# One queue for rows and modulation slices, and the second gate folded into the expert outputs

**Trace summary.** One profiled execution on the slowest core, in us unless ns is written; L12 is line 12 of the kernel. 1 busy time (PEld: TensorE's weight loads), 2 busy tenths in 40 slices (PEclk: granted clock), 3 DMA queues, 4 the chain that ended last, 5 costly groups with the idle time before them and its releaser, 6 DMA issues. The chain is left out here.

```text
span 1013.4 us, 11938 instructions
## 1 busy us (share of the span) xinstructions
PE 913.2 (90%) x4619; PEld 689.4 (68%) x4619; DVE 517.3 (51%) x649; ACT 413.7 (41%) x572; POOL 129.0 (13%) x103
## 2 busy tenths in 40 slices
PE   2799999999996999888999845999999999999775
PEld 2588889999984555447888724767676767676432
DVE  4753232232325666435656464665656565646048
ACT  4621111111104666503243231766666666656123
POOL 0000000000003910000111002112121212231100
PEclk9899999999996999989999975999999999999978
DMA  9425446311002300011121175799999999997194
GB/s 373 198 109 189 149 182 228 107 42 42 2 1 87 104 1 2 25 46 63 63 83 62 42 302 184 270 366 377 378 354 366 361 369 362 367 362 287 72 379 182
DMA packets 39026, 190.91 MB, mean 188 GB/s; under 512 B 9654, under 2 KB 10806, under 8 KB 23992
## 3 DMA queue, kind: packets, MB, share of 16 engines
q1 hardware_dynamic: 28556, 166.56, 43.6%
q0 software_dynamic: 9216, 18.89, 5.0%
q10 hardware_dynamic: 1200, 4.72, 1.2%
HBM read 178.48 MB, written 26.35 MB: 202 GB/s over the span
## 5 line engine op out<-in xcount | busy, mean ns | idle before, releaser
L1581 DVE TENSOR_TENSOR gu_lo<-w_gu,gu_hi 128x2048 fp32r<-128x2048 f32 x64 | 146.3, 2290 | 115.0 <-ACT gu_hi L1480 114.9
L550 PE MATMUL PS<-h_hi,w_hi 128*128 128x384 f32 x432 | 148.2, 343 | 5.4 <-DVE h_lo L413 5.4
L552 PE MATMUL PS<-h_lo,w_hi 128*128 128x384 f32 x432 | 145.2, 336 | 0.0
L554 PE MATMUL PS<-h_hi,w_lo 128*128 128x384 f32 x432 | 145.1, 336 | 0.0
L1480 ACT ACTIVATE gu_hi<-w_gu 128x2048 fp32r<-128x2048 f32 x64 | 122.0, 1908 | 23.3 <-DMA w_gu<-in_w_gu 23.2
L1767 PE MATMUL PS<-gu_hi,xT_hi 128*128 128x512 f32 x256 | 115.9, 453 | 2.5 <-DVE xT_lo L1587 2.5
L1800 PE MATMUL PS<-w_d,aT 128*128 128x512 f32 x256 | 115.3, 593 | 1.2 <-ACT aT L1500 1.2
L1769 PE MATMUL PS<-gu_hi,xT_lo 128*128 128x512 f32 x256 | 101.8, 398 | 0.0
L1768 PE MATMUL PS<-gu_lo,xT_hi 128*128 128x512 f32 x256 | 101.5, 396 | 0.0
L550 PEld LDWEIGHTS PS<-h_hi,w_hi 128*128 128x128 f32 x432 | 81.7, 189 | 14.2 <-issue 11.0
L552 PEld LDWEIGHTS PS<-h_lo,w_hi 128*128 128x128 f32 x432 | 81.8, 189 | 1.0 <-issue 1.0
(11 more groups left out here) (191 smaller groups left out, 1371.6 us busy)
## 6 DMA issues: line engine op xcount, KB each, us to landing
w_gu<-in_w_gu SPq DMA_DIRECT2D x64, 1024.0 KB, 10.0
w_d<-in_w_down SPq DMA_DIRECT2D x32, 1024.0 KB, 10.2
wm<-in_w_mod SPq DMA_DIRECT2D x10, 2048.0 KB, 8.0
w_raw<-in_w_in SPq DMA_DIRECT2D x18, 512.0 KB, 8.7
yt<-y_rows SPq DMA_DIRECT2D x9, 1024.0 KB, 13.4
xt<-in_x_all SPq DMA_DIRECT2D x9, 512.0 KB, 3.3
h_rows<-h SPq DMA_DIRECT2D x9, 512.0 KB, 2.6
y_all<-yt SPq DMA_DIRECT2D x9, 512.0 KB, 2.7
```

What stands on the lines that cost most here:

```text
L550: pe.matmul(o, w_hi[b][:, k, :], h_hi[:, k, tok], start=k == 0, stop=False)
L552: pe.matmul(o, w_hi[b][:, k, :], h_lo[:, k, tok], start=False, stop=False)
L554: last = pe.matmul(o, w_lo[b][:, k, :], h_hi[:, k, tok], start=False, stop=k == KD - 1)
L1581: dve.tensor_tensor(gu_lo[:, n % 3, h, :], w_gu[:, n % 3, h, :], raw(gu_hi[:, n % 2, h, :]), ALU.subtract).then_inc(s_lo, 1)
```

**Timings so far.**

| what | value |
|---|---|
| time, median of 3 runs | 1015.23 us (1015.1 to 1015.82) |
| the profiled execution: its own time, its span | 1015.25 us, 1013.4 us |
| busy over the span: TensorE / VectorE / ScalarE | 90% / 51% / 41% |
| 0 to 25 us: TensorE busy, DMA busy share, GB/s | 6.11 us, 0.94, 372 |
| 25 to 50 us: TensorE busy, DMA busy share, GB/s | 18.73 us, 0.50, 206 |
| 780 to 860 us (experts): TensorE / VectorE / ScalarE busy | 80.00 / 47.24 / 50.09 us |
| 950 to 1013 us (end): TensorE / VectorE busy | 41.07 / 34.22 us |
| load of one tile's expert rows, 1024 KB: median from issue to landing | 13.4 us |

**Task.**

```python
def trunk_layer(x, cvec, ...):
    sh1, sc1, g1, sh2, sc2, g2 = adaln(cvec, w_mod, b_mod)   # silu(cvec) @ w_mod + b_mod
    h = rmsnorm(x, norm1_g) * (1 + sc1) + sh1
    q, k, v, bg, cg, xin = project(h, w_in)
    attn, conv = ...
    x = x + g1 * (concat(rmsnorm(attn), rmsnorm(conv)) @ w_o)
    h2 = rmsnorm(x, norm2_g) * (1 + sc2) + sh2
    x = x + g2 * hier_moe(h2, ...)     # 32 experts, each token goes to 2 of them
    return x, k, v
y = rmsnorm(trunk_layer(x), final_g)
```

**Modification.** Two parts. First, x is stored in HBM by partition (`x_all` is 128 x 9 x 1024), its three loads move from ScalarE's queue to SyncE's, and they alternate there with the first two modulation slices. Second, g2 is multiplied into each expert's result: VectorE builds a mix of the two g2 rows for each expert (`blend`; `of_ctx` is 1 for a row of a context token) and multiplies it with the result in PSUM (`out`), which ScalarE copied before. The last stage then has no multiplication with g2; for tiles 0 and 4 VectorE also forms the sum of the two expert rows, and TensorE forms it for the other seven.

```diff
                     sp.dma_start(craw[:], a["cvec"]).then_inc(s_cvec, 16)
+                    rows_in(0)
                     sp.dma_start(ident[:], a["ident"]).then_inc(s_ident, 16)
+                    rows_in(1)
                     first_slice(0)
+                    rows_in(2)
                     first_slice(1)
...
-                    for part, size in enumerate([2, 3, 4]):
-                        first = [0, 2, 5][part]
-                        act.dma_start(xs[:, first:first + size, :],
-                                      a["x_all"][first * P:(first + size) * P, :].rearrange(
-                                          "(t p) n -> p t n", p=P)).then_inc(s_xload[part], 16)
...
-                        sp.dma_start(xt[b][:], a["x_all"][ds(t * P, P), :]).then_inc(s_xt[b], 16)
+                        sp.dma_start(xt[b][:], a["x_all"][:, t, :] if isinstance(t, int) else
+                                     a["x_all"][:, ds(t, 1), :].rearrange("p a n -> p (a n)")).then_inc(s_xt[b], 16)
...
-                    def out(n):
-                        act.wait_ge(s_down, n + 1)
...
-                        act.activation(halves(yrows[:, n % 2, :]), PS[:, 5:7, :], ACT.Copy
-                                       ).then_inc(s_y, 1)
...
+                    def blend(n):
+                        if n >= 2:
+                            dve.wait_ge(s_out[n % 2], 16 * (n // 2))
+                        dve.scalar_tensor_tensor(yrows[:, n % 2, :], g2row[:, 1, :], of_ctx[:, n:n + 1],
+                                                 g2row[:, 0, :], ALU.mult, ALU.add
+                                                 ).then_inc(s_blend, 1)
+
+                    def out(n):
+                        dve.wait_ge(s_blend, n + 1)
+                        dve.wait_ge(s_down, n + 1)
+                        dve.tensor_tensor(halves(yrows[:, n % 2, :]), PS[:, 5:7, :],
+                                          halves(yrows[:, n % 2, :]), ALU.mult).then_inc(s_y, 1)
...
                     for n in range(NE):
+                        if n >= 2:
+                            out(n - 2)
                         if n + 1 < NE:
                             low(n + 1, 1)
                         if n + 2 < NE:
...
                         product(n)
                         if n + 2 < NE:
                             xlow(n + 2)
+                        if n >= 1:
+                            blend(n - 1)
+                    out(NE - 2)
+                    blend(NE - 1)
+                    out(NE - 1)
...
                     def combine(t):
-                        dve.wait_ge(s_sum, t + 1)
-                        dve.tensor_tensor(halves(yt[:, t, 0, :]), PS[:, 2 * (t % 4):2 * (t % 4) + 2, :],
-                                          halves(g2row[:, t // NB, :]), ALU.mult).then_inc(s_g2, 1)
-                        dve.wait_ge(s_g2, t + 1)
-                        x = yt[:, t, 0, :].rearrange("p (k n) -> p k n", k=KD)
-                        dve.tensor_tensor(x, x, cat[:, :, t * P:(t + 1) * P], ALU.add
+                        x, first = yt[:, t, 0, :].rearrange("p (k n) -> p k n", k=KD), None
+                        if t in DVE_SUMS:
+                            dve.wait_ge(s_yt[t], 16)
+                            dve.tensor_tensor(yt[:, t, 0, :], yt[:, t, 0, :], yt[:, t, 1, :],
+                                              ALU.add).then_inc(s_dsum, 1)
+                            dve.wait_ge(s_dsum, DVE_SUMS.index(t) + 1)
+                            first = x
+                        else:
+                            dve.wait_ge(s_sum, PE_SUMS.index(t) + 1)
+                            first = PS[:, 2 * (t % 4):2 * (t % 4) + 2, :].rearrange(
+                                "p a (k n) -> p (a k) n", n=P)
+                        dve.tensor_tensor(x, first, cat[:, :, t * P:(t + 1) * P], ALU.add
                                           ).then_inc(s_x3, 1)
...
                     pe.wait_ge(s_y, NE)
-                    for t in range(NT):
+                    for t in PE_SUMS:
                         pe.wait_ge(s_yt[t], 16)
                         if t >= 4:
-                            pe.wait_ge(s_g2, t - 3)
+                            pe.wait_ge(s_x3, t - 3)
```

More of the change, by code:

```diff
@@ L235, in later_slice, with rows_in @@
                         sp.dma_start(wm[:], a["w_mod"][m + 4]).then_inc(s_wmb, 16)
+                    def rows_in(part):
+                        tiles_in = slice([0, 2, 5][part], [2, 5, 9][part])
+                        sp.dma_start(xs[:, tiles_in, :], a["x_all"][:, tiles_in, :]
+                                     ).then_inc(s_xload[part], 16)
                     sp.dma_start(craw[:], a["cvec"]).then_inc(s_cvec, 16)
+                    rows_in(0)
                     sp.dma_start(ident[:], a["ident"]).then_inc(s_ident, 16)
+                    rows_in(1)
                     first_slice(0)
+                    rows_in(2)
                     first_slice(1)
@@ L1279, in build @@
         s_yt = [sem(f"s_yt{t}") for t in range(NT)]
-        s_g2 = sem("s_g2")
         s_sum = sem("s_sum")
+        s_dsum = sem("s_dsum")
+        s_blend = sem("s_blend")
         s_x3 = sem("s_x3")
@@ L1288, in build @@
         LAP = (NE + 2) // 3
+        DVE_SUMS = (0, 4)
+        PE_SUMS = [t for t in range(NT) if t not in DVE_SUMS]
         HALF = KD // 2 * 2 * FE
@@ L1324, in build @@
             gtab = sb6("gtab", [P, NE])
+            of_ctx = sb6("of_ctx", [P, NE])
+            octx = sb6("octx", [P, 1])
             empty = sb6("empty", [P, NE])
@@ L1414, in _ @@
                     pool.memset(xrows[:, 2, TOPK * NT * P - 2 * D:], 0.0).then_inc(s_xclear, 1)
-                    pool.wait_ge(s_tab, 3)
+                    pool.wait_ge(s_tab, 4)
                     def gather(n):
@@ L1448, in one_round @@
                     def one_round(r):
-                        pool.wait_ge(s_tab, 3 * r + 6)
+                        pool.wait_ge(s_tab, 4 * r + 8)
                         pool.sem_inc(s_pass, 1)
@@ L1502, in turned @@
                                        ).then_inc(s_aT, 1)
-                    def out(n):
-                        act.wait_ge(s_down, n + 1)
-                        if n >= 2:
-                            act.wait_ge(s_out[n % 2], 16 * (n // 2))
-                        act.activation(halves(yrows[:, n % 2, :]), PS[:, 5:7, :], ACT.Copy
-                                       ).then_inc(s_y, 1)
                     act.wait_ge(s_rdve, 1)
@@ L1515, in _ @@
                     act.activation(ex[:], v1[:], ACT.Exp).then_inc(s_rexp, 1)
[L1516 to L1519, removed]
+                    act.wait_ge(s_row7, 1)
+                    act.activation(halves(g2row[:, 0, :]), PS[:, 3:5, :], ACT.Copy
+                                   ).then_inc(s_row7out, 1)
                     high(0, 1)
@@ L1525, in _ @@
                     for n in range(NE):
-                        if n >= 2:
-                            out(n - 2)
                         if n >= 1:
@@ L1535, in _ @@
                             high(n + 2, 1)
-                    out(NE - 2)
                     turned(NE - 1)
-                    out(NE - 1)
                     def one_round(r):
@@ L1552, in one_expert @@
                                 "p (c n) -> p c n", c=FC), ACT.Copy).then_inc(s_aT, 1)
-                            act.wait_ge(s_down, NE + m + 1)
-                            act.activation(halves(yrows[:, 0, :]), PS[:, 5:7, :], ACT.Copy
-                                           ).then_inc(s_y, 1)
                         each_expert(act, r, one_expert)
@@ L1672, in read_table @@
                                                  ALU.add).then_inc(s_tab, 1)
-                        dve.wait_ge(s_tab, 3 * done - 2)
+                        dve.wait_ge(s_tab, 4 * done - 3)
                         dve.tensor_scalar(tabg[:], tab[:], 1, None, ALU.logical_shift_right
@@ L1676, in read_table @@
                         dve.tensor_copy(gtab[:], PS[:, 7, NE:2 * NE]).then_inc(s_tab, 1)
+                        dve.tensor_scalar(of_ctx[:], PS[:, 7, 0:NE], float(TOPK * N_LAT), None,
+                                          ALU.is_gt).then_inc(s_tab, 1)
                     read_table(1)
+                    dve.wait_ge(s_row7, 2)
+                    dve.wait_ge(s_row7out, 1)
+                    dve.tensor_tensor(halves(g2row[:, 1, :]), PS[:, 5:7, :], halves(g2row[:, 0, :]),
+                                      ALU.subtract).then_inc(s_row7out, 1)
                     low(0, 0)
@@ L1683, in _ @@
                     xlow(1)
-                    dve.wait_ge(s_tab, 3)
+                    dve.wait_ge(s_tab, 4)
+                    dve.wait_ge(s_row7out, 2)
                     for n in range(NE):
+                        if n >= 2:
+                            out(n - 2)
                         if n + 1 < NE:
@@ L1715, in one_expert @@
                             dve.wait_ge(s_silu, NE + m + 1)
```

(17 more changed lines are left out.)

**Predicted.** DMA was taken to bound the start, TensorE the expert laps and VectorE the last stage, where the bound would pass to TensorE. Terms: 1015.2 - 8.5 - 7 + 0.4 = 1000.1, stated as 1000.5 us, range 997 to 1005.

**Outcome.** Run time went down by 1.4%.

| | before | after |
|---|---|---|
| median | 1015.16 us (1014.49 to 1015.82, 4 runs) | 1000.62 us (998.75 to 1002.97, 4 runs) |
| the profiled execution: time, span | 1015.25, 1013.4 us | 998.82, 997.0 us |
| ratio of the times | | 0.9858, 95% interval 0.983 to 0.9886 |

The account below looks back on a forecast made before the run.

Parts of the forecast that it names:

- The start was put at 8.5 us: Start: with nothing needed early sharing the rate, projection and all behind it start 32.7 - 24 = 8.5 us earlier.
- the last tiles are byte 6.9 million (about 18 us) and slice 1 is byte 9 million (about 24 us): Start: landing times of x's last tiles and slice 1 in one queue, from their byte positions, if the rate holds.
- The condition that the constants queued behind slice 1 come in time: Start: the 8.5 us gain holds only if constants loaded after slice 1 in the queue arrive in time.
- The laps were put at no change: Expert laps: TensorE stays busy, 10.1 us a lap; VectorE rises from 6.3 to 8.8 us, within its 3.5 us wait.
- The rival: Expert laps: VectorE falls behind, stretching 30 laps by 0.7 us each, 21 us, giving 1021 us; chance of slower 0.03.
- 0.4 us were charged for the last eviction and the instructions ahead of the gathers: Expert stage: the longer last eviction and the extra instructions ahead of the gathers cost 0.4 us.
- The last stage was put at 7 us: Last stage: last addition near 1000 and last finish near 1003 instead of 1007.3 and 1010.4, 7 us less.
- the bound passes from VectorE to TensorE: Last stage: without the multiplication VectorE needs 2.7 us a tile; TensorE's sums, 6.6 then 3.4 us each, become the bound.
- The end of TensorE's sums: Last stage: TensorE starts with tile 1 at about 971 and sums seven tiles: 971 + 6.6 + 6 x 3.4 = 998.
- 3.79 us a tile before: Last stage of the kernel before: VectorE bounds it at 1.22 + 1.22 + 0.16 + 1.28, with small gaps.

Follow-up runs that it names:

- the start alone: Kernel before, plus x stored by partition and its loads in SyncE's queue in order of need; expert and last stages as before: 1010.2 us, ratio 0.9934.
- the end alone: Kernel after, with the start of before and x stored by token; g2 multiplication and split sums kept: 1009.56 us, ratio 0.9947.
- two queues: Kernel after, x still by partition, but its three loads back in ScalarE's queue beside the modulation slices in SyncE's: 1007.97 us, ratio 0.9906.
- x by token: Kernel after, with x stored by token as before, its three loads still in SyncE's queue in the changed order: 1002.12 us, ratio 0.9869.

**Why the prediction was right, and where it was not.**

The forecast was 1000.5 us, and 1000.62 was measured. That it is this close is luck. Between the two profiled executions the kernel gained 16.4 us, where the forecast's terms add up to 15.1 (14.7 as it was rounded): the start gave 1.6 us less than forecast, the stretch between table and last scatter 2.1 us more, the last stage 1.1 us more, and 0.3 us were lost between projection and table. The median lies at the forecast because two of the four executions took 1002.4 and 1003.0 us, at a lower granted clock.

**The main cause.** The kernel became 14.5 us faster (16.4 between the two profiled executions) for two reasons that don't touch each other. First, the rows of x came in order of need in the one queue that also carries the modulation weights. The last four tiles landed at 20.2 us instead of 27.7 and the projection started at 37.65 us instead of 44.52, and the later work moved with it (the table of the experts by 6.6 us). Second, the last stage lost its multiplication and two of TensorE's nine sums, and takes 36.9 us instead of 45.0. Each part alone shows its own gain: with the start alone the projection began at 38.6 us and the median fell by 5.8 us (6.7 by the ratio); with the end alone the last stage took 37.0 us and the median fell by 6.5 (5.4 by the ratio).

**The start was put at 8.5 us; it was 6.9**, and 5.9 in other kernels with the same start. (The forecast's own sum, 32.7 - 24, is 8.7.) The mechanism held: in one queue, in the order of need, the early loads come sooner. It is the order that does it: with the loads of x back in a queue of their own the projection began at 42.4 us, and with only the layout of x undone it stayed at 38.4. The size missed in this step: "the last tiles are byte 6.9 million (about 18 us) and slice 1 is byte 9 million (about 24 us)". The tiles were there at 20.2 us and slice 1 at 25.2. By the rates of the DMA view the first 6.9 MB had moved at about 19.1 us (an estimate from its slices of 1.1 us: the rate is 0, 36 and 153 GB/s in the first three, and over 380 in each from there to that point), and the landing came 1.1 us after that. So the sum of slice 1 started at 25.2 us, 7.4 us sooner than before, when slice 1 landed and tile 6 was turned, both within 0.1 us. The condition that the constants queued behind slice 1 come in time was missed by 0.5 us: a load of the bias came late, and that is nearly all of what the gain shrank by from the sum (7.4) to the projection (6.9). Where the clock was lower at the modulation sum (granted 0.83 instead of 1.00), another 0.9 us went.

**The laps were put at no change; right.** VectorE's busy time rose from 47 to 67 us in 80, TensorE stayed at 80 of 80, and from the first expert matmul to the last scatter it took 329.0 us (329.7 before). The work went into time in which VectorE had waited 3.5 us a lap for ScalarE. The rival, VectorE stretching 30 laps by 0.7 us, did not come. In one lap VectorE's output copy is followed by a split of weights that ends at 809.68 us, and the next expert's first matmul starts at 814.72; the split after it starts at 811.44, when ScalarE's part is done (1.76 us of idle time, 3.49 before).

**0.4 us were charged for the last eviction and the instructions ahead of the gathers; instead the stretch from the table to the last scatter became 1.7 us shorter.** This is the step that had the wrong sign. The charged costs are there but small: VectorE's multiplication out of PSUM takes 1.23 us where ScalarE's took 1.02, and the first gather is issued 1.54 us after the table instead of 1.45. But 0.95 us are gained between the table and the first expert matmul, all of it up to the first turn of gathered rows: in all five kernels with the second part these rows are turned 6.0 to 6.1 us after the table, in the two without it after 7.0. Before, GpSimd issued the first gather while VectorE split weights; now a subtraction of VectorE that reads PSUM stands there, and GpSimd's issue took 1.22 us instead of 2.35. That this overlap is the cause is argued, not shown. The other 0.7 us came in the first laps and isn't the change's: from the first expert matmul to the last scatter it took 329.5 to 329.7 us in the kernel before, with all sums on TensorE and with two queues, and 328.7 to 329.0 in the full change, with either part alone and with x by token. In the first 6 us of it the granted clock was 0.54 before, 0.63 in the two others of the longer group, and 0.71 to 0.75 in the shorter one; why is open.

**The last stage was put at 7 us; it was 8.1.** The forecast was that the bound passes from VectorE to TensorE. That held for the first half: TensorE starts with tile 1 when its rows are there, 3.0 us after tile 0's, and VectorE waits for its first three sums. From 975.76 us on VectorE runs without a wait and takes up the last sum 0.2 us after TensorE has ended it, so at the end the two tie. With all nine sums on TensorE the stage took 40.9 us and VectorE waited for TensorE at each tile. The end of TensorE's sums was forecast well: 29.6 us after the first rows are used (998 - 968.4), and it was 29.4, as the first sum took 5.9 us instead of 6.6 and started 0.3 us later than thought. The rest of the 1.1 us is behind it: the last addition ended 30.8 us after the first rows were used, not 31.6, and the forecast's own 7.3 to 7.4 us were written as 7. VectorE needed 2.53 us a tile instead of 2.7; at 2.7 it would have ended about 1 us behind TensorE (an estimate: 0.17 us more in each of five tiles). (Its 3.79 us a tile before were put together from four durations "with small gaps"; they add up to 3.88 and overlap a little.)

**What to carry to other kernels.**

When loads that are needed at different times start together and DMA bounds them, put them in one queue in the order of need: two queues give the early ones only a part of the rate, which cost 4 to 7 us here. In one queue the layout of the rows showed no effect; in two it was worth about 2 us. Work can move from a stage where its engine is the bound to one where it is idle, if it fits the idle time of each lap and nothing needed at once stands behind it in program order. When a bound passes to another engine, cost that engine too: without the split of the sums, removing the multiplication gave 4.2 of the 8.1 us; the split took the stage to where both engines end together.

**What the runs showed of the hardware.**

**An indirect DMA that GpSimd issues inside a VectorE split (two inputs in SBUF) ends after the split.** The timeline at the first gather, before:

```profile
619.51 4.48 DVE L1581 TENSOR_TENSOR gu_lo<-w_gu,gu_hi 128x2048 fp32r<-128x2048 f32 x2
620.54 2.35 POOL L1422 DMA_INDIRECT xrows<-h_rows,tabg  x1 [29.67 <-DVE gtab L1676]
...
626.06 1.94 PE L1758 MATMUL PS<-ident,xrows 128*128 128x128 f32 x8 [7.23 <-DMA xrows<-h_rows,tabg]
```

and after:

```profile
613.00 1.21 DVE L1690 TENSOR_TENSOR g2row<-PS,g2row 128x1024 f32<-128x1024 f32 x1
614.02 1.22 POOL L1431 DMA_INDIRECT xrows<-h_rows,tabg  x1 [29.76 <-DVE of_ctx L1684]
614.13 4.48 DVE L1575 TENSOR_TENSOR gu_lo<-w_gu,gu_hi 128x2048 fp32r<-128x2048 f32 x2
...
618.50 1.94 PE L1795 MATMUL PS<-ident,xrows 128*128 128x128 f32 x8 [6.28 <-DMA xrows<-h_rows,tabg]
```

A split is VectorE's subtraction `gu_lo<-w_gu,gu_hi`. An issue that starts inside a split ends about 1 us after that split; the one that starts at 614.02, 0.1 us ahead of it, takes 1.22 us. In each of the seven traces 15 to 35 gathers and scatters start inside a split, and each ends 0.84 to 1.10 us after it; of the others all but two a trace take 0.97 to 1.03 us. The scatters in the laps show the same: their median went from 1.01 to 2.28 us, since they now start inside the split that follows the output copy. The scatter at 808.29 ends at 810.56, 0.88 us after the split that ends at 809.68. It costs nothing there, as the rows are wanted only at the end. The Trainium skill's page "SBUF — State Buffer" (section Who interferes with whom) says that a VectorE instruction with two SBUF inputs contends with a GpSimd instruction that reads SBUF, and one with a single SBUF input does not; these traces agree on the first. On the second they hold only the issue at 614.02, which starts inside an instruction with one input in PSUM, and it meets the next split as well. No run here changed this alone, so the cause is argued from the overlap.

**The same stretch takes 4.9 or 7.4 us, by the granted clock.** The stretch is the end of the stage ahead of the routing, from the last turn of `h` to the first matmul that spreads g2. TensorE alone, the full change and then the kernel with all sums on TensorE (columns: stretch, length, busy time with instructions, granted clock, DMA share, GB/s):

```profile
578.68:583.57 4.89, 3.21 (x25) 1.00 0.43 143
```

```profile
580.70:588.12 7.42, 5.75 (x25) 0.53 0.29 94
```

Both do the same 25 matmuls, in the first at 2.4 GHz and in the second nearly all the time at 1.2 GHz. The seven profiles fall into two groups: 4.9 us at a granted clock of 1.00 in the full change, before, with the end alone and with x by token; 7.4 us at 0.53 to 0.55 with all sums on TensorE, with the start alone and with two queues. In the 10 us ahead of it the granted clock is 0.82 to 0.84 in all seven. In the first group TensorE had stood idle for 0.70 to 0.79 us just before the stretch, in the second for 1.07 to 1.30 us. Why one execution gets the clock and the next doesn't is open. Further differences of up to 2 us lie between the start of the projection and the output projection, and of 1 us at the first laps. Whether they make up all of the 3 to 7.5 us by which executions of one kernel differ isn't shown, as one execution of each was traced; in the full change the two quicker executions had a mean granted clock of 0.958, the two slower ones 0.948 and 0.951. An effect of 2 us can't be judged from the median of four such runs. A single stretch is steadier: in the four kernels with the split of the sums the last stage took 36.9 to 37.4 us, and in the four with the order in one queue the projection started at 37.7 to 38.6 us.
